# Attention steps of a four-mixer decoder trunk: low parts six groups ahead instead of eight, and a new order on VectorE

### What does this kernel compute?

```python
for i in range(2):
    u = rms_norm(h, norm_mix[i])
    if i == 0:   # differential attention, 8 pairs of heads of 64
        q, k, v = split(u @ w_qkv)
        lam_full = exp(sum(lam[0]*lam[1])) - exp(sum(lam[2]*lam[3])) + lam_init
        p = softmax(q @ k.T * 0.125 - slope * dist)        # causal
        a = p[:, :, 0] - lam_full * p[:, :, 1]
        mix = (rms_norm(a @ v, subln) * (1 - lam_init)) @ w_o
    else:        # block attention; with one block of 256 it is causal attention, 16 heads of 64
        mix = (softmax(q @ k.T * 0.125 - slope * dist) @ v) @ w_o
    h = h + mix
    u = rms_norm(h, norm_ffn[i])
    h = h + (swiglu(u, gate, up, down) if i == 0 else top2_of_8_experts(u, router, ...))
return rms_norm(h, final_norm)
```

### What was edited?

`LO_AHEAD` = 6 replaces `AHEAD` = 8 in VectorE's calls of `halve_to` in the attention steps of both layers; ScalarE's casts keep eight. Lambda's two products and the router's scaling by its gain move from the place just before the steps to the one after `norm_column`; ScalarE's exponential of lambda comes ahead of the first `split_qk`, and VectorE's first `halve_qk` comes after lambda is finished. `output_rows` of unit t-2 comes ahead of the low parts in steps 2 to 11. At the very end of the program, 43 matmuls of TensorE whose results nothing reads are dropped.

```diff
--- before.py
+++ after.py
@@ -33,6 +33,7 @@
 RING = 7
 HL = 12
 AHEAD = 8
+LO_AHEAD = 6
 GS = 8
 SLOT = GS * GROUP
 BIG = 1e30
@@ -653,10 +654,10 @@
                     squares(3 * layer, q)
                 for j in range(2):
                     split_to(first_group[s0 + j + 1] + AHEAD)
-                split_qk(layer, 0)
                 if layer == 0:
                     act.wait_ge(lam_dot, 1)
                     nc.scalar.activation(small[:, 2:4], small[:, 0:2], ACT.Exp).then_inc(lam_exp, 1)
+                split_qk(layer, 0)
                 for t in range(STEPS):
                     if layer == 0 and t >= 3:
                         head_square(t - 3)
@@ -1151,20 +1152,7 @@
                 sum_squares(2 * layer)
                 halve_to(filled[layer][0])
                 norm_column(2 * layer)
-                norm_diagonals(2 * layer)
-                halve_to(filled[layer][0] + 4)
-                norm_spread(2 * layer)
-                dve.wait_ge(scales_set, 1)
-                copy_qk(layer, 0)
-                halve_to(filled[layer][0] + 6)
-                halve_qk(layer, 0)
                 if layer == 0:
-                    dve.wait_ge(router_in, 16)
-                    nc.vector.tensor_tensor(rt[:, :, :], rt[:, :, :], repeat(gain_cols[:, 3 * KD:4 * KD], 2, E),
-                                            ALU.mult).then_inc(rt_gained, 1)
-                halve_to(filled[layer][0] + AHEAD)
-                if layer == 0:
-
                     dve.wait_ge(lam_in, 16)
                     for i in range(2):
                         ins = nc.vector.tensor_tensor_reduce(
@@ -1173,9 +1161,20 @@
                         if i == 0:
                             link(ins)
                     ins.then_inc(lam_dot, 1)
+                    dve.wait_ge(router_in, 16)
+                    nc.vector.tensor_tensor(rt[:, :, :], rt[:, :, :], repeat(gain_cols[:, 3 * KD:4 * KD], 2, E),
+                                            ALU.mult).then_inc(rt_gained, 1)
+                norm_diagonals(2 * layer)
+                halve_to(filled[layer][0] + 4)
+                norm_spread(2 * layer)
+                dve.wait_ge(scales_set, 1)
+                copy_qk(layer, 0)
+                halve_to(filled[layer][0] + LO_AHEAD)
+                if layer == 0:
                     dve.wait_ge(lam_exp, 1)
                     link(nc.vector.tensor_tensor(small[:, 5:6], small[:, 3:4], small[:, 2:3], ALU.subtract))
                     link(nc.vector.tensor_scalar(small[:, 4:5], small[:, 5:6], -LAM_INIT, None, ALU.add))
+                halve_qk(layer, 0)
                 for t in range(STEPS):
                     if t < FIRST_WO:
                         minima(layer, t)
@@ -1184,16 +1183,18 @@
                             combine(t - 1)
                         else:
                             invert(t - 1)
+                    if 2 <= t < FIRST_WO:
+                        output_rows(layer, t - 2)
                     for s in ends[layer][t - 1] if t else []:
                         if QKV[s - s0][0] == "qk":
                             halve_qk(layer, s - s0)
                     if t < STEPS - 1:
-                        halve_to(fill_middle(layer, t) + AHEAD)
-                    if t >= 2:
+                        halve_to(fill_middle(layer, t) + LO_AHEAD)
+                    if t >= FIRST_WO:
                         output_rows(layer, t - 2)
                     if t in TURN_AT:
                         heads_lo(ATTN[layer], TURN_AT[t], TURN_AT[t] + 1)
-                    halve_to(filled[layer][t + 1] + AHEAD)
+                    halve_to(filled[layer][t + 1] + LO_AHEAD)
                     if FIRST_WO <= t < UNITS:
                         minima(layer, t)
                     if layer == 0 and t % 4 == 2 and 6 <= t < UNITS:
@@ -1782,16 +1783,6 @@
                     mm(ps[:, half, :], pickT[:, tb * P:(tb + 1) * P], ylo[:, ws], start=False,
                        stop=True).then_inc(scatter_mm, 1)
 
-            pe.wait_ge(lo_done, used_at(n, AHEAD))
-            still = ihi[:, :, :].rearrange("p k t -> p (k t)")
-            moving = whi[:, :, :].rearrange("p g n -> p (g n)")
-            for s_at, m_at in ((0, 0), (0, 8), (0, 4), (8, 0), (8, 8), (0, 2)):
-                for _ in range(3):
-                    mm(psB[:, 0, :], still[:, s_at:s_at + P], moving[:, m_at:m_at + W], start=True, stop=True)
-            for s_at, m_at in ((0, 0), (0, 8), (0, 4), (0, 12), (8, 8)):
-                for _ in range(5):
-                    mm(psB[:, 1, 0:T], moving[:, s_at:s_at + P], still[:, m_at:m_at + T], start=True, stop=True)
-
 
 # ---- launch: one core; inputs and outputs as the reference has them ----
 _INS = ["x", "norm_mix", "norm_ffn", "diff_w_qkv", "diff_w_o", "diff_lambda", "diff_subln", "moba_w_qkv", "moba_w_o",
```

### What did one profiled run look like?

The page is one execution under the profiler, slowest core; times in us unless marked ns, Lnnn a source line. Parts: engine busy times, 40 slices in busy tenths (PEclk is TensorE's granted clock), DMA queues, the critical chain, the costliest instruction groups (busy, mean ns, idle before and its releaser), DMA issues.

```text
span 1452.5 us, 22714 instructions
## 1 busy us (share of the span) xinstructions
PE 1436.3 (99%) x7906; PEld 1215.6 (84%) x7906; DVE 1142.8 (79%) x1065; ACT 998.0 (69%) x1316; POOL 119.3 (8%) x142
## 2 busy tenths in 40 slices
PE   9999999999999999999999999999999999999998
PEld 8888999999898778877877877787787777778777
DVE  6776555566657888888888888898888898888887
ACT  5565544446558777777877777787787777778775
POOL 1000000000005410100100100010010010004100
PEclk9999999999999999999999999999999999999999
DMA  9833453474426999999999999999999999999991
GB/s 334 329 125 116 175 185 138 167 251 162 159 97 227 367 385 390 378 383 364 354 388 360 352 388 372 355 374 375 369 349 392 369 352 381 371 366 346 360 389 44
DMA packets 191733, 440.80 MB, mean 303 GB/s; under 512 B 5249, under 2 KB 23874, under 8 KB 191682
## 3 DMA queue, kind: packets, MB, share of 16 engines
q1 hardware_dynamic: 188400, 429.05, 80.6%
q0 software_dynamic: 2544, 8.42, 2.2%
q10 hardware_dynamic: 738, 2.64, 0.5%
HBM read 430.63 MB, written 9.46 MB: 303 GB/s over the span
## 4 chain that ended last, share of the span: by engine, by line
PE 92%; DVE 4%; ACT 3%; issue 1%; POOL 0%; DVEq 0%; ACTq 0%; POOLq 0%
PE psA L1414 10%; PE psA L1416 10%; PE psA L1415 10%; PE psB L1416 10%; PE psB L1414 10%; PE psB L1415 10%; PE psY L1414 9%; PE psY L1416 8%; PE psY L1415 8%; PE psB L1728 2%; DVE wlo L1011 1%; ACT whi L556 1%; PE psY L1562 1%; PE psY L1531 1%; PE psY L1546 1%
## 5 line engine op out<-in xcount | busy, mean ns | idle before, releaser
L1268 DVE TENSOR_TENSOR wlo<-ring,whi 128x2048 fp32r<-128x2048 f32 (+1 forms) x364 | 763.2, 2135 | 122.5 <-ACT whi L736 122.5
L736 ACT CAST whi<-ring 128x1024 fp32r<-128x1024 f32 x676 | 676.6, 1056 | 94.7 <-PE psY L1416 58.6
L1011 DVE TENSOR_TENSOR wlo<-ring,whi 128x1024 fp32r<-128x1024 f32 (+2 forms) x104 | 152.9, 1488 | 56.8 <-ACT whi L556 56.4
L1414 PE MATMUL psY<-whi,hhi 128*128 128x512 f32 x448 | 183.6, 410 | 0.0
L1414 PE MATMUL psB<-whi,ihi 128*128 128x512 f32 x448 | 180.6, 403 | 0.0
L1416 PE MATMUL psB<-whi,ilo 128*128 128x512 f32 x448 | 177.8, 397 | 0.0
L1414 PE MATMUL psA<-whi,ihi 128*128 128x512 f32 x448 | 177.4, 396 | 0.3 <-DVE ilo L1353 0.3
L1416 PE MATMUL psA<-whi,ilo 128*128 128x512 f32 x448 | 177.1, 395 | 0.0
L1416 PE MATMUL psY<-whi,hlo 128*128 128x512 f32 x448 | 177.1, 395 | 0.0
L1415 PE MATMUL psY<-wlo,hhi 128*128 128x512 f32 x448 | 176.7, 394 | 0.0
L1415 PE MATMUL psA<-wlo,ihi 128*128 128x512 f32 x448 | 176.5, 394 | 0.0
(11 more groups left out here) (304 smaller groups left out, 2263.5 us busy)
## 6 DMA issues: line engine op xcount, KB each, us to landing
ring<-in_moe_w_gate SPq DMA_DIRECT2D x57, 2048.0 KB, 9.1
ring<-in_moe_w_up SPq DMA_DIRECT2D x56, 2048.0 KB, 9.4
ring<-in_moe_w_down SPq DMA_DIRECT2D x56, 2048.0 KB, 9.8
ring<-in_ffn_w_gate SPq DMA_DIRECT2D x5, 2048.0 KB, 8.9
ring<-in_ffn_w_up SPq DMA_DIRECT2D x5, 2048.0 KB, 8.2
ring<-in_ffn_w_down SPq DMA_DIRECT2D x5, 2048.0 KB, 7.7
ring<-in_moba_w_qkv SPq DMA_DIRECT2D x8, 1024.0 KB, 7.5
ring<-in_diff_w_qkv SPq DMA_DIRECT2D x6, 1024.0 KB, 13.6
```

Of the source, the lines that this page charges most:

```text
L736: nc.scalar.copy(hi_of(NG + m, 2), item_part(ring, j, g, 2)).then_inc(hi_done, 2)
L1011: nc.vector.tensor_tensor(part_of(wlo, s, g, size), part_of(ring, s, g, size), f(hi_of(m, size)), ALU.subtract).then_inc(lo_done, size)
L1268: nc.vector.tensor_tensor(item_part(wlo, j, g, step), item_part(ring, j, g, step), f(hi_of(NG + m, step)), ALU.subtract).then_inc(lo_done, ...
L1414: mm(ps, xh, wh, start=start, stop=False, skip_group_check=shared)
```

### What were the times without the change?

| | us |
|---|---|
| median of 3 executions (1452.6 to 1454.23) | 1453.02 |
| the profiled execution's own time | 1454.59 |
| its span in the trace | 1452.5 |
| TensorE busy, 0 to 20 / 20 to 40 / 40 to 60 | 17.48 / 19.60 / 18.00 |
| VectorE busy, 20 to 40 / 40 to 60 | 15.67 / 15.76 |
| ScalarE busy, 20 to 40 / 40 to 60 | 10.29 / 12.54 |
| TensorE busy, 480 to 1400 (the expert loop) | 920 of 920 |
| second attention layer, 322 to 440: TensorE waited for VectorE's output rows | 0.4 |
| second attention layer: TensorE waited for ScalarE's turned probabilities | 0.2 |

### What was expected?

TensorE was taken to bound the attention stretches, stopping briefly for softmax results; 3.0 us from the first layer, 0.3 from the second and about 0.7 hidden made 4.0 us, so 1449.0 us, range 1446.2 to 1452.0.

### What happened to the run time?

Run time stayed within half a per cent, down by 0.45%.

With the change the kernel takes 1447.26 us (median of 6 executions, 1446.88 to 1448.35) against 1453.43 us beside it: ratio 0.9955, 95% interval 0.9945 to 0.9965, or 6.2 us less. Its profiled execution has a span of 1445.4 us, 7.1 us less than the 1452.5 us of before. Twenty further executions of the kernel before fall into two groups, 12 from 1452.8 to 1453.3 us and 8 from 1454.6 to 1454.9 us, so its median beside a run is 1453.24 us in one set and 1454.38 us in another; what parts the groups no run shows.

The account below looks back on a forecast made before the run.

Parts of the forecast that it names:

- the mechanism: Attention stretches: VectorE, in program order, stops for the newest cast, 18 waits, 18.2 us; TensorE pays 4.5 us in the first layer.
- TensorE's 4.5 us of waits: First attention layer: 1.8 us for output rows, 1.7 for mixed probabilities, 1.0 for exponentials; two thirds, 3.0 us, would go.
- Stops that modelled matmul ends hide: In front of the attention waits, modelled matmul ends hide about 0.7 us more to gain, an estimate.
- The second layer was given 0.3 us: Second attention layer: the like waits of TensorE are 0.6 us, of which 0.3 us would be gained.
- The other two parts of the change: Attention: lambda's products leave the gap before the first minima, rows' scaling comes ahead of low parts; no separate size given.
- The 43 dropped matmuls at the end: After the last scatter: they end at 1451.33 us, output stores issue until 1449.86 us and land later; counted as nothing.
- The strongest way to no gain: Attention steps: later low parts meet next unit's minima; TensorE waits 1.2 us once in four steps, about 5 us; 1454 us.

### Why the forecast held, and which of its terms were off

**The main cause is the depth.** The kernel became 6.2 us faster because VectorE's low parts no longer ask for the newest cast. With the depth of six alone, and everything else as before, it took 1447.77 us, against 1447.26 us with the whole change and 1453.24 us for the kernel before beside it; with the whole change but a depth of eight, 1450.39 us. The forecast put this first, and the mechanism was right: VectorE works in program order, a low part that waits for ScalarE holds up the minima, the mixing and the output rows behind it, and TensorE stops for those. VectorE's waits for casts fell from 18.2 to 5.0 us in the first attention layer and from 25.8 to 1.0 us in the second. The Trainium skill, in "TensorE: Matmul & The Clock Gate" (the table of specifications under its title), calls the instruction queues of ScalarE and VectorE strict FIFOs; the trace agrees, with minima at 42.91 us whose scores had started at 39.73 us.

**It is the distance to the cast that counts in the steps, not the later work.** With low parts eight ahead as before but casts ten ahead, the first layer's stretch from the first product with the values to the last turn (transpose) of probabilities took 67.26 us, as with the change (67.25) and not as before (70.44); the second layer, from its norm's spread to its last product with the values, took 89.59 us (89.40 with the change, 90.40 before). With low parts two groups later still, four ahead, these stretches changed by 0.04 us at most. In the first units, the stretch from the first norm's spread to the first product with the values, distance and lateness are not separated, since the casts ran ten ahead only from the first step on; that the depth is the cause there too is shown by the depth alone, which took this stretch from 15.73 to 14.07 us.

**The sum was too small: 4.0 us forecast, 6.2 us measured.** The time lay inside the range of 1446.2 to 1452.0 us. In the traces the attention layers gained 5.96 us: 4.96 us in the first, all between its norm's spread and its last turn of probabilities, and 1.00 us in the second. One term had about the right size and three were too small.
- Of TensorE's 4.5 us of waits for output rows, mixed probabilities and exponentials in the first layer, two thirds were to go, 3.0 us. In the stretch that became shorter they fell from 3.9 to 0.8 us, so 3.1 us went. Behind the last turn 0.4 us more went, but there the layer did not become shorter (35.84 us before and after).
- Only those three kinds of wait were counted. In the same stretch TensorE also waited 1.1 us once for the low part of the attention heads, which VectorE makes in the same program order; after the change this wait was gone. The forecast had put this term at nothing. The line of the kernel before:

```profile
98.92 0.36 PE L1414 MATMUL psA<-xhi,whi 128*128 128x256 f32 x1 [1.12 <-DVE xlo L1030]
```

- Stops that modelled matmul ends hide were put at 0.7 us. All of TensorE's listed stops in that stretch fell from 5.0 to 1.0 us, so about 1.0 us of the 4.96 us does not show in the list; whether it is hidden stops is not shown.
- The second layer was given 0.3 us, from waits of 0.6 us; it gained 1.00 us. With TensorE's wait for the heads' low parts its listed waits fell from 1.0 to 0.4 us, so 0.4 us of the gain does not show in the list.

**The other two parts of the change were credited with a share and have none at this depth.** The forecast let lambda's products leave the gap before the first minima, and the rows go ahead of the low parts. With lambda, its exponential and the router's scaling put back, the kernel took 1447.71 us, and the stretch from the first norm's spread to the first product with the values 0.10 us longer. The depth alone matches the whole change in every stretch within 0.11 us. With the new order but a depth of eight, the layers do gain, 2.8 us by the trace (0.32 + 1.83 + 0.63), although VectorE's waits for casts in the first layer stayed at 18.5 us; as we read it, because less work stands behind the waiting low parts. It is a second cure for the same stops, and the two did not add.

**The 43 dropped matmuls at the end brought no gain, as forecast.** Without them and with nothing else changed the kernel took 1454.45 us beside 1453.24 us, ratio 1.0003 (0.9994 to 1.0012).

**The strongest way to no gain did not happen.** It said that VectorE has little room, so that TensorE would wait for low parts made later, 1.2 us in every fourth step; its sum did not come out either, since over the 36 steps of both layers that is 10.8 us and not about 5. TensorE's wait for the weights' low parts is 0.2 us once over both layers, with six ahead and with four. VectorE had room: the time that it used to wait for casts became waits for scores ahead of the minima (10.9 us after the change in the first layer, where the kernel before lists none), and there it holds up no finished scores.

### What carries over to other kernels?

Where two engines work one behind the other in program order, let the second trail the first by more than the newest piece, or whatever stands behind the waiting piece pays as well; the sign of it is a long total of short waits for the neighbour, on an engine with time to spare, while the limiting engine stops for something else that this engine makes. Take the distance out of the follower's lead rather than adding it to the leader's if the leader's buffer is short: ten groups ahead in a ring of twelve moved the same fault to ScalarE and cost 3.08 us at the end of the layer, about 1.2 us of it because TensorE's clock fell behind the longer stop. Two cures for the same stops did not add here, so try each alone before crediting either.

### What did the runs show of the hardware?

The scatter behind the expert loop ran at either level of TensorE's clock, after the same pause. In the profiled execution of before it had a granted clock of 0.50 (1.2 GHz), after TensorE had stopped 2.99 us for VectorE; after the change it was 1.00 (2.4 GHz), after a stop of 2.97 us. These are the stretches of the two scatters (stretch, length, busy time of TensorE, its weight loads, VectorE, ScalarE and GpSimd with counts, granted clock, DMA share, GB/s), first before, then after:

```profile
1440.60:1443.80 3.20, 3.10 (x7) 2.48 (x8) 2.16 (x4) 1.02 (x3) 0.24 (x1) 0.50 0.04 14
```

```profile
1434.30:1436.30 2.00, 1.89 (x8) 1.42 (x8) 1.70 (x3) 0.35 (x1) 0.00 (x0) 1.00 0.02 6
```

From the scatter's first matmul to the end of the span this makes 11.8 us (1452.5 - 1440.69) or 11.0 us (1445.4 - 1434.41): the 0.8 us that the traces differ by behind the loop. Whether the level has to do with the change is not shown, as each kernel was profiled once. The scatter's matmuls took 0.39 to 0.48 us in all three kernels with low parts six ahead, also in the one that keeps the last matmuls; most took 0.63 us in the kernel before, in it without the last matmuls, in it with casts ten ahead and in the changed kernel with low parts four ahead. In the changed kernel with low parts eight ahead the clock fell in the middle of the scatter, from matmuls of 0.39 to 0.40 us to 0.63 us. A stop within a layer can cost the clock too: with casts ten ahead TensorE stopped 2.65 us at the end of the first attention layer, and behind it the granted clock was 0.50 from 125.6 to 128.4 us. The Trainium skill, in "TensorE: Matmul & The Clock Gate", Part 1, says that the clock is throttled by default and that activity releases it; the 0.50 behind a pause agrees, and the 1.00 behind an equally long one shows that the length of the pause alone does not decide it.
